# Two-layer hybrid decoder trunk on eight cores: the statistics of x taken in a pass of their own, norm matmuls that lag, and two weight transfers issued later

## The edit

At the start, GpSimd issues the transfers of two slots instead of four; the third waits for tile 5 of x and the fourth for tile 7. The meta tokens land in a contiguous scratch tile and are copied. The wave multiplies each tile one step before the preceding tile is squared and summed; the sum is four tensor-tensor additions that halve the tile in place, instead of a reduce; the norm's matmuls follow two v units later. For the second half, x is fetched twice: once during the third gate/up block of the first half's layer 1, where it is squared and summed into `xsum`, and once during the `down` matmuls, where it is only multiplied into `hb`; two row and two column matmuls replace the sixteen per tile. The final scaling is all on VectorE.

```diff
+WAVE = [("L", 0), ("L", 1), ("S", 0), ("N", 0), ("V0", 0), ("L", 2), ("S", 1), ("N", 1), ("V0", 1), ("L", 3), ("S", 2), ("N", 2),
...
+                    if (hf, l, bi) == (0, 1, 2) and 1 <= j <= 9:
+                        if j <= 8:
+                            work.append(Work("square", 1, 0, c=j - 1))
+                        if j >= 2:
+                            work.append(Work("sum", 1, 0, c=j - 2))
+                            work.append(Work("fetch_x", 1, 0, c=j, s=0) if j < 8 else Work("fetch_x", 1, 0, c=j - 8, s=1))
...
-                                    if part == 0:
-                                        work.append(Work("load", 1, 0, c=c))
-                                    elif part == 1:
-                                        work.append(Work("sum", 1, 0, c=c))
-                                        if c < 6:
-                                            work.append(Work("fetch_x", 1, 0, c=c + 2))
-                                    else:
-                                        work.append(Work("norm", 1, 0, c=c, u=(take(),)))
+                                if count in (1, 2):
+                                    work.append(Work("nrow", 1, 0, g=count - 1, groups=tuple(GROUPS[1]), u=(take(),), s=1))
+                                    work.append(Work("ncol", 1, 0, g=count - 1, groups=tuple(GROUPS[1]), u=(take(),), s=1))
+                                c, part = divmod(count - 1, 3)
+                                if part == 0 and 0 <= c < 8:
+                                    work.append(Work("load", 1, 0, c=c))
+                                    if c < 6:
+                                        work.append(Work("fetch_x", 1, 0, c=c + 2, s=1))
...
-                    if held is not None:
-                        norm_of(held)
-                        held = None
+                    for x in held:
+                        x[1] += 1
+                    while held and held[0][1] >= 2:
+                        norm_of(held.pop(0)[0])
...
-                    e.tensor_reduce(rrow[:, t0:t0 + n], x_square(it.hf, it.c).rearrange("p k t -> p t k"), mybir.AxisListType.X,
-                                    ALU.add).then_inc(*x_summed.mark((it.hf, it.c)))
+                    for half in (8, 4, 2):
+                        e.tensor_tensor(sq[:, 0:half, :], sq[:, 0:half, :], sq[:, half:2 * half, :], ALU.add).then_inc(*x_added.mark((it.hf, it.c, half)))
+                        e.wait_ge(*x_added.at((it.hf, it.c, half)))
+                    e.tensor_tensor(o, sq[:, 0, :], sq[:, 1, :], ALU.add).then_inc(*x_summed.mark((it.hf, it.c)))
...
-                elif it.kind == "scale" and it.s == 1:
+                elif it.kind == "scale":
...
-            for i in range(NSLOT):
-                fetch(i)
+            fetch(0)
+            fetch(1)
             e.dma_start(out=ident_bf[:, :], in_=cst_d[:, 0:128]).then_inc(*consts_bf.mark("id", 16))
             e.dma_start(out=U_bf[:, :], in_=cst_d[:, 384:512]).then_inc(*consts_bf.mark("u", 16))
+            e.wait_ge(*x_in[5].at(0))
+            fetch(2)
+            e.wait_ge(*x_in[7].at(0))
+            fetch(3)
...
-                if it.kind == "scale" and it.s == 0:
-                    ...
-                    e.tensor_tensor(h, h, acc[:, t0:t0 + tn].unsqueeze(1).broadcast_to([128, 4, tn]), ALU.mult).then_inc(*scaled_pool.mark((it.hf, t0, it.j)))
```

More of the change, by code:

```diff
@@ L30 @@
 FINAL_GROUPS = ((0, 512), (512, 256), (768, 256))
-WAVE = [("L", 0), ("L", 1), ("N", 0), ("V0", 0), ("N", 1), ("V0", 1), ("L", 2), ("N", 2), ("V0", 2), ("L", 3), ("N", 3), ("V0", 3),
[3 rows of a table removed]
-SCALE_DVE = [(), (2, 3), (0, 1, 2)]
+WAVE = [("L", 0), ("L", 1), ("S", 0), ("N", 0), ("V0", 0), ("L", 2), ("S", 1), ("N", 1), ("V0", 1), ("L", 3), ("S", 2), ("N", 2),
[4 rows of a table added]
 NSLOT = 4
@@ L160, in __init__ @@
                     self.ending[it.hf, it.l, it.kind, it.groups[it.g]] = order[-1]
-            if it.kind in ("nrow", "ncol"):
+            if it.kind in ("nrow", "ncol") and not it.s:
                 self.sum_of[id(it)] = self.ending[it.hf, it.l, phase, it.groups[it.g]]
@@ L333, in schedule @@
                         add("load", c=i)
-                        add("sum", c=i)
                         if i == 1:
                             add("ones")
+                    elif kind == "S":
+                        add("square", c=i)
+                        add("sum", c=i)
                     elif kind == "N":
@@ L411, in finish @@
                                     later.append([(1 + kq if (hf, g) != (1, 2) else 0) + 1, lambda kq=kq: work.append(
-                                        Work("scale", hf, l, g=g, j=kq, groups=parts, s=int(hf == 1 and kq in SCALE_DVE[g])))])
+                                        Work("scale", hf, l, g=g, j=kq, groups=parts))])
                         later.append([2, finish])
@@ L422, in schedule @@
                             if last and (hf, l) == (0, 1):
-                                c, part = divmod(count - 2, 3)
-                                if 0 <= c < 8:
-                                    if part == 0:
-                                        work.append(Work("load", 1, 0, c=c))
-                                    elif part == 1:
-                                        work.append(Work("sum", 1, 0, c=c))
-                                        if c < 6:
-                                            work.append(Work("fetch_x", 1, 0, c=c + 2))
-                                    else:
-                                        work.append(Work("norm", 1, 0, c=c, u=(take(),)))
+                                if count in (1, 2):
[6 more added lines that the diff above has]
+                                        work.append(Work("fetch_x", 1, 0, c=c + 2, s=1))
                                 count += 1
@@ L539, in build_nc @@
         banks = [es.enter_context(nc.psum_tensor(f"bank{i}", [128, 512], F32)) for i in range(8)]
+        xsum = mx[:, 14:16, :].rearrange("p a b -> p (a b)").bitcast(F32)[:, 0:NX]
         ident_f = cst[:, 0:128]
@@ L570, in build_nc @@
         col_ready = signal("col_ready")
-        scaled_pool = signal("scaled_pool")
-        scaled_dve = signal("scaled_dve")
+        scaled = signal("scaled")
+        x_added = signal("x_added")
+        x_used = signal("x_used")
         squares = signal("squares_ready")
@@ L596, in build_nc @@
             x_again, stored, consts, consts_bf, state_in, state_out, prep, hb_loaded, x_squared, x_summed, x_ln, x_row, x_col,
-            row_ready, col_ready, scaled_pool, scaled_dve, squares,
+            row_ready, col_ready, scaled, x_added, x_used, squares,
             ones_set, act_gates, dve_gates, og_ready, conv_done, res_sq, res_sum, hb_ready, silu_done, ff_ready,
@@ L603, in x_tile @@
             t0, n = CHUNKS[hf][c]
+            if hf == 0 and c == 0:
+                return scr[:, 0, 0:KC * NM].rearrange("p (k t) -> p k t", k=KC)
             if hf == 0:
@@ L616, in weight, with keys_scaled @@
             return lambda k, off, n: wb[w % NSLOT][:, k * width + off:k * width + off + n]
-        def scaled(hf, l, s):
+        def keys_scaled(hf, l, s):
             return st_kt.at((hf, l, s)) if s >= 2 else taken[BANK_A].at(lay.step[hf, l, s][0][1])
@@ L653, in norm_of @@
                 e.matmul(banks[b][0:n, 256:257], lhsT=rrow[:, t0:t0 + n], rhs=ones_f[:, 0:1], start=True, stop=True).then_inc(*full[b].mark(m))
-            held = None
+            held = []
             e.wait_ge(*consts.at("cols"))
@@ L659, in tensor @@
                 if it.kind == "norm":
[L660 to L663, removed]
+                    held.append([it, 0])
                 elif it.kind == "v":
@@ L708, in tensor @@
                         e.wait_ge(*ones_set.at((it.hf, it.l)))
-                        e.wait_ge(*scaled(it.hf, it.l, s - 1))
+                        e.wait_ge(*keys_scaled(it.hf, it.l, s - 1))
                         bank_free(it.u[1])
@@ L757, in tensor @@
                     b, m = it.u[0]
+                    src = xsum if it.s else acc
                     bank_free(it.u[0])
-                    e.wait_ge(*res_sum.at(lay.last_sum(it)))
-                    e.matmul(banks[b][:, 0:tn], lhsT=ones_f, rhs=acc[:, t0:t0 + tn], start=True, stop=True).then_inc(*full[b].mark(m))
+                    e.wait_ge(*(x_summed.at((1, 7)) if it.s else res_sum.at(lay.last_sum(it))))
+                    e.matmul(banks[b][:, 0:tn], lhsT=ones_f, rhs=src[:, t0:t0 + tn], start=True, stop=True).then_inc(*full[b].mark(m))
                 elif it.kind == "ncol":
                     b, m = it.u[0]
+                    src = xsum if it.s else acc
                     bank_free(it.u[0])
-                    e.wait_ge(*res_sum.at(lay.last_sum(it)))
+                    e.wait_ge(*(x_summed.at((1, 7)) if it.s else res_sum.at(lay.last_sum(it))))
                     for c in lay.cols_of(it):
                         t0, n = chunks[c]
```

(67 more changed lines are left out.)

## What the kernel has to compute

```python
h = jnp.concatenate([meta, x], axis=1)            # [8, 16 + 2048, 2048]
for l in range(2):
    hn = rmsnorm(h, norm_mix_w[l])
    proj = hn @ w_in[l]                           # q k v og gates u gb gc
    ...
    hm = mlstm_group(q, k, v, ig, fg)             # sequential over time
    hm = sigmoid(og) * rmsnorm(hm, mlstm_norm_w[l])
    hc = short_conv_group(u, gb, gc, conv_w[l])
    h = h + concatenate([hm, hc]) @ w_out[l]
    hf = rmsnorm(h, norm_ffn_w[l])
    h = h + (silu(hf @ w_gate[l]) * (hf @ w_up[l])) @ w_down[l]
out = rmsnorm(h, norm_final_w)[:, 16:]
```

## The kernel as it stood

| what | before |
|---|---|
| median of 3 executions (range) | 5807.54 us (5807.15 to 6696.71) |
| the profiled execution | 5844.44 us |
| its span, core 2 | 5842.9 us (cores: 5801.4 to 5842.9) |
| granted TensorE clock, cores 0 to 3 / 4 to 7 | 0.984 / 0.989 |
| busy share PE / DVE / ACT / POOL | 97% / 36% / 20% / 5% |
| issue to landing, 1024 KB of weights / x tile into `qv` | 8.8 to 9.5 us / 6.0 us |
| moved in 0 to 20 / 20 to 40 / 40 to 60 / 60 to 80 us | 134 / 208 / 302 / 12 GB/s |
| PE busy, 35 to 145 us | 85.7 us, granted clock 0.66 to 0.77 by stretch from 40 us on |
| PE busy, 2850 to 2900 / 2900 to 2950 / 2950 to 3000 us | 38.85 / 33.10 / 33.10 us, clock 0.86 / 0.80 / 0.80 |

### Profiler output for the unedited kernel

How to read it: one execution, slowest core, us unless ns; L and a number is a source line. 1 busy time by engine, 2 the same in 40 slices (tenths; PEclk the granted TensorE clock), 3 DMA queues, 4 the chain that set the end, 5 groups by cost and what they waited for, 6 DMA issues and landing times.

```text
span 5842.9 us, 83980 instructions; the slowest of 8 cores (5801.4 to 5842.9 us)
## 1 busy us (share of the span) xinstructions
PE 5674.8 (97%) x31322; PEld 3063.9 (52%) x31322; DVE 2131.6 (36%) x4076; ACT 1163.3 (20%) x2655; POOL 274.9 (5%) x421
## 2 busy tenths in 40 slices
PE   5999999999999999999879999999999999999997
PEld 4666666666677444444335544444445544444444
DVE  3454322323346332222454532222233453223224
ACT  2343100001443310000234321000023412000003
POOL 0000000000000000000020000000000000000001
PEclk7899999999999999999989999999999999999999
DMA  4435444444444534444345434444433333444433
GB/s 105 66 59 84 73 72 77 75 75 75 71 66 70 94 73 76 80 76 76 83 129 129 77 73 79 76 75 75 79 73 73 73 73 74 76 78 78 77 71 96
DMA packets 75225, 461.11 MB, mean 79 GB/s; under 512 B 9552, under 2 KB 13904, under 8 KB 32848
## 3 DMA queue, kind: packets, MB, share of 16 engines
q0 software_dynamic: 57888, 411.26, 40.4%
q1 hardware_dynamic: 16944, 44.46, 2.3%
HBM read 849.10 MB, written 17.83 MB: 148 GB/s over the span
## 4 chain that ended last, share of the span: by engine, by line
PE 95%; DVE 2%; issue 1%; ACT 1%; DMA 1%; DVEq 0%; ACTq 0%; SPq 0%
PE bank L644 89%; PE bank L676 4%; DVE rrow L794 1%; DMA hT<-x 1%; DVE hb L790 1%; ACT scr L1123 0%; PE bank L728 0%; PE bank L717 0%; PE bank L716 0%; PE bank L715 0%; PE bank L760 0%; DVE hT L972 0%; PE bank L652 0%; PE bank L737 0%; PE bank L729 0%
## 5 line engine op out<-in xcount | busy, mean ns | idle before, releaser
L644 PE MATMUL bank<-hb,wb 128*128 128x512 bf16 (+2 forms) x19072 | 3614.7, 352 | 2.1 <-ACT rrow L1142 1.9
L644 PEld LDWEIGHTS bank<-hb,wb 128*128 128x128 bf16 x19072 | 1870.1, 98 | 1698.0 <-issue 8.7
L644 PE MATMUL bank<-mx,wb 128*128 128x512 bf16 (+3 forms) x8752 | 1687.8, 356 | 7.5 <-DVE mx L909 7.5
L644 PEld LDWEIGHTS bank<-mx,wb 128*128 128x128 bf16 x8752 | 860.9, 98 | 830.6 <-issue 30.5
L1136 ACT ACTIVATE scr<-scr 128x512 f32<-128x512 f32 (+2 forms) x396 | 231.3, 584 | 2994.9 <-DVE scr L992 2994.8
L972 DVE TENSOR_TENSOR hT<-bank,hT 128x512 f32<-128x512 f32 (+3 forms) x584 | 366.4, 627 | 908.8 <-PE bank L644 908.5
L996 DVE TENSOR_TENSOR scr<-bank,scr 128x512 f32<-128x512 f32 (+2 forms) x396 | 251.3, 634 | 1006.6 <-PE bank L644 1004.6
L992 DVE TENSOR_TENSOR scr<-bank,rrow 128x512 f32<-128x512 f32 (+2 forms) x396 | 251.2, 634 | 655.1 <-PE bank L644 655.1
L676 PE MATMUL bank<-wb,hb 128*128 128x256 bf16 (+3 forms) x2176 | 272.6, 287 | 58.6 <-DVE hb L790 55.9
L979 DVE TENSOR_TENSOR acc<-acc,scr 128x512 f32<-128x512 f32 (+3 forms) x278 | 188.0, 676 | 259.5 <-ACT scr L1123 259.5
L676 PEld LDWEIGHTS bank<-wb,hb 128*128 128x128 bf16 (+1 forms) x2176 | 218.3, 102 | 103.7 <-issue 63.4
(11 more groups left out here) (114 smaller groups left out, 1932.2 us busy)
## 6 DMA issues: line engine op xcount, KB each, us to landing
wb<-w_gu POOLq DMA_DIRECT2D x176, 1024.0 KB, 8.8
wb<-w_in POOLq DMA_DIRECT2D x92, 1024.0 KB, 9.5
wb<-w_dn POOLq DMA_DIRECT2D x64, 960.0 KB, 8.5
wb<-w_out POOLq DMA_DIRECT2D x32, 1024.0 KB, 9.1
wb<-w_dn POOLq DMA_DIRECT2D x32, 896.0 KB, 8.4
hT<-x SPq DMA_DIRECT2D x16, 1024.0 KB, 11.4
out<-hT SPq DMA_DIRECT2D x12, 1024.0 KB, 4.3
qv<-x SPq DMA_DIRECT2D x8, 1024.0 KB, 6.0
```

The source lines that it names most:

```text
L644: mm = e.matmul(banks[b][:, 0:tn], lhsT=wap(k, off, 128), rhs=src[:, k, t0:t0 + tn], start=i == 0, stop=i == len(order) - 1)
```

## Measured

Faster: a run takes 1.5% less time than it did.

The changed kernel takes 5722.48 us against 5807.72 us: 0.9852 of the time before, with a 95% interval of 0.983 to 0.9874, or about 85 us less. In some executions the cores of one die run at a lower granted clock; what follows therefore compares cores 4 to 7, or, where those are the disturbed ones, cores 0 to 3.

What follows compares the result with a forecast made beforehand. TensorE, 97% busy, was taken to bound the kernel, so only its idle and slow-clock stretches could be won. Terms of 58 + 6 + 32 + 13 = 109 to 120 us gave 5690 us, range 5655 to 5724.

Steps and rivals of the forecast that it cites:

- the four terms: Savings predicted between the halves (58 us), before the gate sums (6 us), at the start (32 us) and at the end (13 us).
- the wait and the clock of that stretch: Down matmuls between the halves: 44.9 us of norm waits and lost clock, 163 us against 98 us; 58 us counted.
- The caution: Between the halves: part of the lost clock may be this core's alone, so 58 us was counted.
- the wait before the gate sums: TensorE's 13.8 us wait while GpSimd scales; with 18 us of scaling moved to VectorE, 5 to 8 us back.
- the start: First eight tiles: two weight slots fewer, multiplying ahead and lagging norms win 32 us as a whole.
- the held weight slots: At the start, nothing runs until meta lands at 34.9 us; two slots fewer are worth about 16 us.
- the end: VectorE's addition takes 4.54 us while GpSimd scales, TensorE waits 14.36 us; scaling on VectorE wins 13 us.
- The way to a slower kernel: Gate/up block: VectorE's sums for late x tiles delay evictions, some 90 us; added scaling eats other gains; about 5830 us.
- the two terms between the halves: Norm waits and clock in the down matmuls, 58 us, and TensorE's wait before the gate sums, 6 us.
- in case the clock recovered: The whole kernel: total gain 109 to 120 us, nearer the upper end if the clock recovers.
- The largest term: Between the halves: 58 us from removing norm matmul waits and the slow clock among the down matmuls.

## Review

### Why the direction was right, and two of the four terms were not

**The main cause.** The kernel won 85 us, from 5807.7 to 5722.5 us, chiefly because TensorE no longer stands, in its own order, before eight norm matmuls between the two halves. On core 4 the 448 `down` matmuls there took 161.0 us before and 100.0 us after. With the second half's statistics put back between them (x then fetched once), and all else as in the changed kernel, the waits returned at 5 us each (40.1 us), the stretch was 159.0 us, and cores 0 to 3 took 5775 to 5783 us against 5714 to 5720 us. That part alone is worth some 60 us.

**Right: the wait and the clock of that stretch.** The prediction took the 44.9 us of waits and the length at the first matmuls' rate, 98 us, and counted 58 us. It measured 61 us: 45 of waits, 13 from a granted clock that rose from 0.83 to 1.00, 3 from fewer norm matmuls. The caution that part of the lost clock might belong to one core was not needed. The halving additions in place of the reduce were not what helped: with them alone the waits shrank from 5.6 to 5.0 us.

**Right in cause, low in size: the wait before the gate sums.** TensorE's wait of 13.8 us ahead of the second half's gate sums was put down to GpSimd's scaling, and 5 to 8 us were expected back; it gave 10.0 us on core 4 (the wait fell from 13.8 to 3.9 us). With the scaling put back on GpSimd the wait was 13.85 us again, and gate operations of 0.18 us took 4.4 us. The eight pieces took GpSimd 35.8 us in all in the kernel before, 4.5 us each, so that four of the six small operations of VectorE in that chain lasted about as long as one of GpSimd's. The Trainium skill says on its page "SBUF — State Buffer", section "SBUF: two separate sides", that GpSimd shares a pair of ports with VectorE's operations on two SBUF inputs or in a two-port mode, and that whichever starts first holds it for its whole instruction while the other blocks. The trace agrees: 4.36 us for a two-input operation beside pieces of 4.5 us, and VectorE's gate evictions, which read their columns from PSUM, kept their 0.23 us meanwhile. One-input operations were stretched as well (4.38 us); in which mode they ran, no run shows.

**Wrong in size: the start.** The step that failed is "32 us for the start as a whole": 16 us by two weight slots fewer ahead of x, and as much again because multiplying ahead and lagging norms would remove most waits. The first matmul did come 18.8 us earlier on core 4 (16.55 instead of 35.34 us), but the first mLSTM step only 5.6 us earlier (9 us by the median of cores 4 to 7). Lead and lag moved together: VectorE's small eviction of one tile's gate columns still stood ahead of its next multiplication, and it waited for a norm that now followed the next tile's v matmuls. That closed a loop of 8.56 us per tile, where the kernel before had 8.4 us, and TensorE ran in it at a granted clock of 0.67. With the lag, tile 1 went through it twice: its gate columns were evicted 16.2 us after its multiplication instead of 8.2 us, which took back 8 of the 12.8 us that the tile was ahead. With the wave reordered so that two tiles are multiplied ahead of that eviction, tiles came every 5.2 us, the first step at 109.5 us, and the cores ended 28 us sooner.

**Near in size, but not needed and not kept: the held weight slots.** The prediction gave two slots fewer ahead of x 16 us. With the hold kept and the meta tile fetched in its old pieces, the first matmul ran at 21.92 us on core 4, 13 us sooner than before. But with the meta tile as rows and all four slots issued at the start again, it ran at 14.63 us, and the kernel was as fast (5718 us against 5714 to 5721 us on cores 4 to 7). What had kept the kernel before waiting until 34.8 us was the meta tile's transfer, 2048 pieces of 64 bytes that took 32.7 us to land behind four slots of weights; as 128 rows it took 12.0 us with the same four slots. The Trainium skill, page "DMA: Bandwidth & Descriptors", section "Queues, rings and completion order", says that each DMA engine takes turns, a packet at a time, between the queues that have work. The times to landing fit that: many small pieces take long beside four slots of weights, and 19.3 us beside two; the turns themselves no run shows. Either remedy is enough, and the change has both; a kernel with neither and the rest of the change was not run. The hold does bring the later tiles of x sooner, but the loop hid that; in the reordered wave, taking the hold away cost 11 us.

**Wrong in size: the end.** 13 us were expected from ending GpSimd's hold on VectorE; it gave 4.7 us on core 4 (with the scaling alone put back on GpSimd, the end took 4.5 us longer). Four pieces of 2.28 us now stand between the additions on VectorE, where four stretched additions of 3.6 to 4.5 us stood: TensorE's wait fell from 14.35 to 9.58 us and its next one rose from 5.97 to 6.88 us. The step that failed is the price of the added work: the prediction named it, but counted 13 us of a wait of 14.36 us as won.

**The way to a slower kernel did not come.** Its first step was that VectorE, sitting at the sums of late tiles of x in the gate/up block, holds its evictions back and with them TensorE. That would have shown as waits of TensorE; on core 4 it ran that whole block (2613.26 to 2806.64 us) without one, in 193.55 us, as long as the same block took before without any sums in it.

The total came out 32 us above the forecast of 5690 us. On core 4 the start was counted 26 us too high and the end 8 us, against 3 us and 4 us too little for the two terms between the halves, together 27 us; besides, the forecast went some 8 us above the sum of 109 us in case the clock recovered. The largest term was right, and it carried the result. That the time lies within the range forecast, 5655 to 5724 us, is in part luck: it is less than 2 us from the upper end, with two of the four terms far too high. The likelier outcome by the prediction's chances, faster by over 2% (0.52), did not come; the one within 2% (0.46) did.

### What to carry to other kernels

Before counting on a lead or a lag, write down the loop through all engines, small evictions included: if lead and lag shift together, or one tiny instruction in an in-order engine still closes the ring, the pace stays as it was (8.4 and 8.56 us here; 5.2 us once the ring was open), and the lag adds a turn before the first result. Statistics that a TensorE instruction waits for belong under an earlier stretch in which VectorE has time, even at the price of reading the input twice. An early start is worth what the slowest loop behind it lets through, so measure such a step again after that loop is gone.

### What was not expected of the hardware

- A stretch of dense matmuls broken by eight pauses of about 5.6 us was granted a mean clock of 0.83 on core 4, and the same matmuls without the pauses 1.00; that cost 13 us beside the 45 us of the pauses themselves.
- Operations on 36 columns of VectorE took 4.3 to 4.4 us instead of 0.18 to 0.20 us while GpSimd scaled, so short operations suffered most in proportion: of a chain of six, four were stretched so, and three of these fell into TensorE's wait of 13.8 us.
- On core 4, 128 KB of meta tokens took 32.7, 19.3, 13.9 or 12.0 us to land: in 64-byte pieces behind four slots of weights, the same behind two, as rows beside two, as rows beside four. The last two show that as rows the tile no longer landed later with more slots.
